# Expert down weights in whole rows, both column halves summed together, gathers in the transposes' PSUM bank

## The chip, the core and the metric

The kernel runs on one core of a Trainium2 chip. The metric is the device time of one execution in microseconds (us), lower is better. A core has TensorE (PE, with its weight loads listed as PEld), VectorE (DVE), ScalarE (ACT), GpSimd (POOL) and SyncE (SP), each with its own instruction stream, and 16 DMA engines that serve the transfers which SP mostly issues. TensorE writes its results to eight PSUM banks of 128 partitions by 512 fp32 numbers; the others read them there.

## What is computed

One layer of a hybrid encoder over 256 tokens of width 1024, all in fp32: a projection into three mixers and their gates, cross attention to 256 memory tokens, a mixture of 16 experts, and a final norm. The change lies in the mixture of experts, apart from the layout of one load of the memory. In short:

```
g_idx = top 1 of 4 groups;  e_idx = top 2 of the 4 experts in it;  comb = their weights
for e in range(16):
    a = silu(hf @ w_gate[e]) * (hf @ w_up[e])        # 1024 -> 512
    y = y + comb_dense[:, e:e + 1] * (a @ w_down[e]) # 512 -> 1024
x = x + y;  out = rmsnorm(x, g_final)
```

The cross attention sums over memory tokens, so their order has no effect on it as long as keys and values share it.

## The kernel before

The dense part (projection, mixers, branches, cross attention) takes up to about 270 us. After it each token is routed, and the 16 experts are worked off in one long loop, `for n in range(EXPERTS + 3)`, which is written out in the same form on PE, ACT and DVE. Each expert has room for 64 tokens (CAP); what exceeds that goes to a loop behind `If(over > 0)`, which is not entered with these inputs.

**Weights.** An expert has 2 MB each of gate, up and down weights. They come in chunks of 512 KB, two chunks a unit, in a fixed order (UNITS): for each n four units ("gu", n, q) of gate and up, and from n = 2 on two units of down weights of earlier experts. 38 chunk places (19 slots of a unit) in buffers that earlier stages have left are filled in rotation; SP waits for `spent` of the unit that held the place and issues the next load (L419). One unit, SOLO, has a place of its own. A gate or up chunk is read as 4 KB pieces. A down chunk is 256 rows by one half (512) of the columns, so that it is read as 2 KB pieces.

**PE at step n.** `gate_up_at(n, q)` for q = 0 to 3 (L1858 gate, L1859 up) multiplies the expert's 64 gathered tokens by 256 rows of weights; gate and up run side by side in two column halves of the array. Experts n and n+1 make a pair p. Around it stand the small jobs:
- `gather` (L1833): tokens of the next group are picked by a matmul with a 0/1 matrix, two blocks of 128 input columns at a time, in steps with n%4 of 2 and 3; ACT and DVE copy the result out (`cols_out`; they count `cols_even` and `cols_odd`).
- `act_T` (L1865, even n) and `sel_T` (L1841, L1845, odd n): transposes of the pair's activations and of its selection matrix, both in bank 2; ACT copies them out (L840, counted by `act_cols`; L845 and L846, counted by `sel_cols`).
- `down` (L1876): the pair's activations times one column half of its down weights, two experts side by side, into bank 1. Even n has half 0 of a pair, odd n half 1.
- `y_hi` (ACT, L857) and `y_lo` (DVE, L1408) split the weighted result of `down` into a rounded part and its rest, in one buffer each.
- `scatter` (L1884): four matmuls add both parts of one half to the tokens' rows in banks 4 to 7.

Half h of pair p is multiplied at n = 2p+2+h and scattered at n+1, after the transpose and before the next `down`. The last expert pair's second half has its own code (`down_last` L1901, `scatter_last` L1913). After that come the sums of squares (ACT, L904), the gain (DVE, L1461), the scale and the stores.

PE, ACT and DVE each follow their own written order, and SP the order of UNITS. No scheduler moves anything.

Of the kernel before, what the change touches and what calls it, by code (L numbers as in the profile page):

```python
# [93 lines left out]
def expert_units(lag):  # L94

    out = []
    for n in range(EXPERTS + lag):
        if n < EXPERTS:
            out += [("gu", n, q) for q in range(4)]
        if n >= lag:  # L100
            out += [("down", n - lag, j) for j in range(2)]
    return out
# [6 lines left out]
               + [("down", k, j) for k in (2 * p, 2 * p + 1) for j in range(2)]]  # L109
SOLO = UNIT["gu", 2, 3]  # L110
# [20 lines left out]
def program(nc, a, out):  # L131
    ctx = ExitStack()
    with ctx:
# [248 lines left out]
        def _(sp):  # L382
# [26 lines left out]
            def load_chunk(slot, c, units):  # L409
# [11 lines left out]
            for n, (name, c, src, kn, cols) in enumerate(CHUNK):  # L421
# [21 lines left out]
                if n == LAST["v"]:  # L443
                    sp.wait_ge(s_("cols_pe"), COLS["h"] + 4)
                    sp.dma_start(hm[:, :, :], a["mem"][0].rearrange("(t p) d -> p t d", p=P)).then_inc(mem_in, 16)
# [45 lines left out]
            sp.dma_start(g_fin, a["g_final"].partition_broadcast(P)).then_inc(s_("gfinal_in"), 16)  # L491
# [16 lines left out]
        def _(g):  # L508
# [3 lines left out]
            def link(ins):  # L512
# [8 lines left out]
                            pattern=[[-1, P]], channel_multiplier=1).then_inc(s_("ident_set"), 1)  # L521
# [47 lines left out]
        def _(act):  # L569
            act.dma_start(g_rows[:, :], a["g_mix"][0].rearrange("(k p) -> k p", p=P)).then_inc(s_("gmix_in"), 16)  # L570
# [88 lines left out]
            for n in range(CHUNKS):  # L659
# [3 lines left out]
                if n == LAST["k"] + 2:  # L663
                    act.wait_ge(s_("rows_in"), 16 * (len(ROWS) + 3))
                    act.activation(da[:, 0:8], a_log, ACT.Exp).then_inc(s_("a_exp"), 1)
                    act.wait_ge(s_("lam_dots"), 2)
                    act.activation(lam[:, 2:4], lam[:, 0:2], ACT.Exp).then_inc(s_("lam_exp"), 1)
# [9 lines left out]
                if name == "bcd":  # L677
# [4 lines left out]
                    act.activation(sp_e, sp_z, ACT.Exp, scale=-1.0).then_inc(s_("dt_exp"), 1)  # L682
                if n == FIRST["bcd"] + 1:
                    act.wait_ge(s_("consts_set"), 1)
# [4 lines left out]
                if n == LAST["bcd"] + 1:  # L689
                    act.wait_ge(s_("early_T"), 2)  # L690
# [162 lines left out]

            def y_hi(p, src, weights, units):
                act.wait_ge(s_("combs_ready"), weights)
                act.wait_ge(spent, units)
                act.activation(yh[:, :], src[:, :], ACT.Copy, scale=combs[:, p % 2:p % 2 + 1]).then_inc(s_("y_hi"), 1)  # L857
# [13 lines left out]
            for n in range(EXPERTS + 2):  # L871
                g, e, p = n // PER, n % PER, n // 2 - 1
                if n == PER:
                    act.wait_ge(s_("overflow_ready"), 1)
                    over = act.value_load(overflow[0:1, 1:2], min_val=0, max_val=1)
                if n < EXPERTS:
                    silu(gate_bank(n), n, UNIT["gu", n, 3] + 1)
                if e >= 2 and g + 1 < GROUPS:
                    cols_out(g + 1, 2 * (e - 2), bank[3], 4 * (g + 1) + 2 * (e - 2) + 1)
# [4 lines left out]
                if 2 <= n <= EXPERTS:  # L884
# [3 lines left out]
            with act.If(over > 0):  # L888
                with act.Fori(0, ROUNDS) as r:
                    for g in range(GROUPS):  # L890
                        for j in (0, 2):
                            cols_out(g, j, bank[3], r * EXPERTS + EXPERTS + 4 * g + j + 1)
                        for p in (2 * g, 2 * g + 1):
# [4 lines left out]
                            for half in range(2):  # L898
                                y_hi(p, bank[1], r * PAIRS + PAIRS + p + 1, r * PASS + PASS + 12 * p + 8 + 2 * half + 2)
# [17 lines left out]
        def _(dve):  # L917
# [21 lines left out]
            for t in range(T):  # L939
# [3 lines left out]
                if t == 0:  # L943
                    dve.wait_ge(s_("g_cols_pe"), 1)
# [47 lines left out]
            def softplus_begin():  # L992

                dve.wait_ge(s_("dt_exp"), 1)
# [12 lines left out]
            def softplus_end():  # L1007
# [4 lines left out]
                dve.wait_ge(s_("a_exp"), 1)  # L1012
# [52 lines left out]
            for n in range(CHUNKS):  # L1065
# [9 lines left out]
                if n == LAST["k"] + 1:  # L1075
                    dve.wait_ge(s_("early_T"), 1)
                    dve.tensor_copy(vecT[:, :], pO[:, 0:50]).then_inc(s_("vecT_ready"), 1)
                if n == 5:

                    dve.wait_ge(s_("consts_set"), 1)  # L1080
# [11 lines left out]
                if n == LAST["k"] + 2:  # L1092
# [6 lines left out]
                    dve.wait_ge(s_("lam_exp"), 1)  # L1099
# [310 lines left out]

            dve.wait_ge(s_("ranks_pe"), 1)
# [9 lines left out]
            for n in range(EXPERTS + 2):  # L1421
# [4 lines left out]
                if n == PER:  # L1426
                    dve.wait_ge(s_("overflow_ready"), 1)
                    over = dve.value_load(overflow[0:1, 1:2], min_val=0, max_val=1)
                if e == 1 and g + 1 < GROUPS:
# [5 lines left out]
                if e >= 2 and g + 1 < GROUPS:  # L1435
                    cols_out(g + 1, 2 * (e - 2) + 1, bank[3], 4 * (g + 1) + 2 * (e - 2) + 2)
                if 2 <= n <= EXPERTS:
                    y_lo(yl[:, :], yh[:, :], p, bank[1][:, :], n - 1)
# [601 lines left out]
```

## Time and profile before

| | |
|---|---|
| time, median of 3 runs (lowest, highest) | 506.68 us (505.97, 506.74) |
| span of the profiled execution, first to last instruction | 504.1 us |
| what lies around the span, median less span | 2.6 us |
| PE busy, share of the span | 489.8 us, 97% |
| ACT busy, DVE busy | 196.6 us (39%), 249.4 us (49%) |
| DMA moved | 149.28 MB, mean 296 GB/s |

The profile's page gives only the span of the profiled execution, so the 2.6 us is the difference to the median of the plain runs. PE busy counts each matmul to its modelled end, so 97% does not mean that it could not be closer packed. A fp32 matmul appears as two records. Times within the trace count from the span's start. The expert loop runs from about 284 to 494 us.

### The profile page before, as it was taken

The numbers are of one execution on the slowest core, as the hardware profiler recorded it, in microseconds if no ns is written. First come the engines' busy times: TensorE is split into PE (matmuls) and PEld (weight loads), VectorE is DVE, ScalarE is ACT, GpSimd is POOL, SyncE is SP. The second block draws the span as 40 slices with busy tenths as digits, with TensorE's granted clock in tenths as the row PEclk, the third lists the DMA queues.
The fourth block names the chain that finished last, engine by engine and source line by source line (L and its number), as shares of the span: only waits on it lengthen the run. The fifth ranks groups of instructions, "written<-read, shape, count | busy, mean of one in ns | idle before, by whom it ended". The sixth has DMA issues, their size and how long they took to land.

```text
span 504.1 us, 7151 instructions
## 1 busy us (share of the span) xinstructions
PE 489.8 (97%) x2784; PEld 333.7 (66%) x2784; DVE 249.4 (49%) x469; ACT 196.6 (39%) x353; POOL 15.7 (3%) x30
## 2 busy tenths in 40 slices
PE   8999999999999999999999999999999999999993
PEld 8998998788888888878998534433443344433331
DVE  3764787988788689976664621111111111111113
ACT  5464667557626555345674211111211121111113
POOL 2000000000120000000100000000000000000000
PEclk9999999999999999999999999999999999999998
DMA  7797675543456448986799799999999999999992
GB/s 254 240 324 212 206 236 182 167 151 114 129 172 202 155 132 226 381 309 210 280 406 402 279 409 403 399 400 400 403 404 400 399 400 405 403 401 399 399 364 89
DMA packets 68026, 149.28 MB, mean 296 GB/s; under 512 B 8790, under 2 KB 15124, under 8 KB 67988
## 3 DMA queue, kind: packets, MB, share of 16 engines
q1 hardware_dynamic: 67684, 148.24, 81.0%
q8 instruction: 24, 0.39, 0.3%
q10 hardware_dynamic: 304, 0.53, 0.3%
q14 instruction: 14, 0.11, 0.1%
HBM read 147.69 MB, written 1.05 MB: 295 GB/s over the span
## 4 chain that ended last, share of the span: by engine, by line
PE 51%; issue 45%; DVE 2%; ACT 1%; POOL 0%; POOLq 0%; DVEq 0%; ACTq 0%
PE bank L1480 14%; PE bank L1481 14%; PE bank L1482 14%; PE bank L1487 2%; PE bank L1503 1%; PE bank L1591 1%; PE bank L1614 1%; PE bank L1587 1%; DVE al L957 1%; PE bank L1753 0%; PE bank L1736 0%; ACT ah L593 0%; PE bank L1776 0%; PE bank L1705 0%; PE bank L1745 0%
## 5 line engine op out<-in xcount | busy, mean ns | idle before, releaser
L971 DVE TENSOR_TENSOR wl<-raw,wh 128x1024 fp32r<-128x1024 f32 (+1 forms) x80 | 94.2, 1197 | 31.8 <-ACT wh L593 30.2
L593 ACT ACTIVATE wh<-raw 128x1024 fp32r<-128x1024 f32 (+1 forms) x80 | 81.5, 1041 | 55.7 <-PE bank L1482 40.3
L1480 PE MATMUL bank<-wh,ah 128*128 128x512 f32 (+2 forms) x248 | 95.1, 384 | 0.8 <-issue 0.8
L1481 PE MATMUL bank<-wl,ah 128*128 128x512 f32 (+2 forms) x248 | 93.3, 376 | 0.0
L1482 PE MATMUL bank<-wh,al 128*128 128x512 f32 (+2 forms) x248 | 93.3, 376 | 0.0
L1480 PEld LDWEIGHTS bank<-wh,ah 128*128 128x128 f32 x248 | 46.7, 188 | 9.3 <-issue 1.3
L1482 PEld LDWEIGHTS bank<-wh,al 128*128 128x128 f32 x248 | 46.6, 188 | 8.6
L1481 PEld LDWEIGHTS bank<-wl,ah 128*128 128x128 f32 x248 | 46.7, 188 | 7.8
L1480 PE MATMUL bank<-ah,wh 128*128 128x256 f32 x160 | 45.6, 285 | 0.6 <-DVE wl L971 0.4
L1481 PE MATMUL bank<-al,wh 128*128 128x256 f32 x160 | 45.3, 283 | 0.0
L1482 PE MATMUL bank<-ah,wl 128*128 128x256 f32 x160 | 45.3, 283 | 0.0
L1408 DVE SCALAR_TENSOR_TENSOR y_lo<-bank,ant,y_hi 128x512 fp32r<-128x512 f32 x15 | 11.3, 751 | 64.4 <-ACT y_hi L857 64.4
L857 ACT ACTIVATE y_hi<-bank,ant 128x512 fp32r<-128x512 f32 x15 | 10.3, 687 | 67.5 <-PE bank L1876 67.5
L1480 PEld LDWEIGHTS bank<-ah,wh 128*128 128x128 f32 x160 | 30.7, 192 | 1.0 <-issue 0.9
L1481 PEld LDWEIGHTS bank<-al,wh 128*128 128x128 f32 x160 | 30.7, 192 | 0.1
L1482 PEld LDWEIGHTS bank<-ah,wl 128*128 128x128 f32 x160 | 30.7, 192 | 0.0
L1403 DVE TENSOR_TENSOR kT<-bank,kT 64x512 f32<-64x512 f32 x8 | 5.5, 688 | 48.7 <-ACT kT L852 48.7
L1403 DVE TENSOR_TENSOR normg<-bank,normg 64x512 f32<-64x512 f32 x8 | 5.5, 688 | 43.0 <-ACT normg L852 43.0
L852 ACT ACTIVATE kT<-bank 64x512 f32<-64x512 f32 x8 | 4.7, 593 | 49.3 <-PE bank L1859 49.3
L852 ACT ACTIVATE normg<-bank 64x512 f32<-64x512 f32 x8 | 4.7, 591 | 48.8 <-PE bank L1859 48.8
L1859 PE MATMUL bank<-wh_raw,expert_cols 128*64 128x512 f32 x52 | 23.6, 592 | 0.0
L1858 PE MATMUL bank<-wl_raw,expert_cols 128*64 128x512 f32 x48 | 21.7, 592 | 0.0
(372 smaller groups left out, 910.1 us busy)
## 6 DMA issues: line engine op xcount, KB each, us to landing
raw<-in_w_in SPq DMA_DIRECT2D x48, 512.0 KB, 5.0
wh_raw<-in_w_exp_up SPq DMA_DIRECT2D x13, 512.0 KB, 12.3
raw<-in_w_branch SPq DMA_DIRECT2D x12, 512.0 KB, 4.2
wl_raw<-in_w_exp_gate SPq DMA_DIRECT2D x12, 512.0 KB, 11.3
gates<-in_w_exp_gate SPq DMA_DIRECT2D x11, 512.0 KB, 11.1
raw<-in_w_exp_up SPq DMA_DIRECT2D x11, 512.0 KB, 12.5
gates<-in_w_exp_down SPq DMA_DIRECT2D x10, 512.0 KB, 10.6
gates<-in_w_exp_up SPq DMA_DIRECT2D x9, 512.0 KB, 11.1
```

The source lines that it names most:

```text
L593: act.activation(dst, src, ACT.Copy, scale=scale).then_inc(done, 1)
L852: act.activation(act_pair[n // 2 % 2][row_half[n % 2], :], src[r, :], ACT.Silu).then_inc(s_("gate_silu"), 1)
L857: act.activation(yh[:, :], src[:, :], ACT.Copy, scale=combs[:, p % 2:p % 2 + 1]).then_inc(s_("y_hi"), 1)
L971: dve.tensor_tensor(wl[:, n % RING, 0:sz], raw[:, n % RING, 0:sz], wh[:, n % RING, 0:sz].bitcast(F32), ALU.subtract)\
L1403: dve.tensor_tensor(rows, src[r, :], rows, ALU.mult).then_inc(s_("act_rows"), 1)
L1408: dve.scalar_tensor_tensor(out=dst, in0=src, scalar=combs[:, p % 2:p % 2 + 1], in1=hi.bitcast(F32), op0=ALU.mult, op1=ALU.subtract).then_i ...
L1480: pe.matmul(dst, st[0], mv[0], start=start, stop=False, skip_group_check=True)
L1481: pe.matmul(dst, st[0], mv[1], start=False, stop=False, skip_group_check=True)
L1482: return pe.matmul(dst, st[1], mv[0], start=False, stop=stop, skip_group_check=True)
L1487: pe.matmul(dst[:, 0:P], ident[:, :], ident[:, :], start=True, stop=True)
L1858: pe.matmul(dst[gate, :], st, gw[:, kk, :], start=(kt == 0), stop=(kt == KD - 1), skip_group_check=True)
L1859: mm = pe.matmul(dst[up, :], st, uw[:, kk, :], start=(kt == 0), stop=(kt == KD - 1), skip_group_check=True)
```

## The change

1. **Down weights in whole rows.** For the pairs p = 0 to 6 a unit ("rows", p, kt) holds, for both experts of the pair, 128 rows by all 1024 columns: a chunk has 4 KB pieces. There are four such units a pair, two at even and two at odd n, in the places where the "down" units stood. The last pair (experts 14 and 15) keeps the "down" units.
2. **Both halves at once.** `down_rows(kt)` multiplies block kt of the activations by both column halves, into banks 1 and 3 (`y_bank`). kt 0 and 1 come at even n, 2 and 3 at odd n, so that both halves of the pair are complete at the end of the odd step.
3. **Scatters.** Both scatters of a pair move to the next even step: half 0 between `gate_up_at(n, 1)` and `gate_up_at(n, 2)`, half 1 behind `act_T`. ACT's `y_hi_second` waits until scatter 0 is done, since there is one y buffer. Odd steps have no scatter, except for the last pair's.
4. **Gathers** use bank 2 instead of bank 3 (now taken). The first of a step moves to between q = 1 and q = 2; the transposes wait until it is copied out; the second waits for `sel_cols` (odd n) or `act_cols` (even n) instead of `cols_even`.
5. **Small things.** The memory rows are loaded as 8 KB a partition; SOLO is ("gu", 2, 1) instead of ("gu", 2, 3); several semaphores with the same order of events are merged into one; one unused increment is dropped.

The core of the diff, with the new function:

```diff
-        if n >= lag:
+        if lag <= n < EXPERTS:
+            out += [("rows", (n - lag) // 2, 2 * ((n - lag) % 2) + j) for j in range(2)]
+        if n >= EXPERTS:
             out += [("down", n - lag, j) for j in range(2)]
...
+                elif what == "rows":
+                    src = a["w_exp_down"][0, 2 * n + c % 2][P * j:P * j + P, :]
...
+            def y_hi_second(p, scattered):
+                act.wait_ge(s_("scatter_pe"), scattered)
+                scaled_hi(p, y_bank[1])
...
+            y_bank = (bank[1], bank[3])
+            def down_rows(kt, fill):
+                slot, times = fill
+                pe.wait_ge(*landed(slot, times))
+                for half, dst in enumerate(y_bank):
+                    for i in range(2):
+                        mm = pe.matmul(dst[row_half[i], :], aT[:, kt, row_half[i]], HOMES[2 * slot + i][0][:, 512 * half:512 * half + 512],
+                                       start=(kt == 0), stop=(kt == 3), skip_group_check=True)
+                mm.then_inc(spent, 1)
...
+                if n % 2 == 0 and 4 <= n <= EXPERTS:
+                    scatter(p - 1, 0)
                 if fetches:
                     pe.wait_ge(s_("sel_ready"), g + 2)
                     pe.wait_ge(s_("cols_odd"), 2 * g + e)
-                    gather(g + 1, 2 * (e - 2), bank[3])
+                    if n % 2 == 0:
+                        pe.wait_ge(s_("sel_cols"), p + 1)
+                    gather(g + 1, 2 * (e - 2), bank[2])
+                gate_up_at(n, 2)
+                gate_up_at(n, 3)
+                if fetches:
+                    pe.wait_ge(s_("cols_even"), 2 * (g + 1) + e - 1)
...
-                    pe.wait_ge(s_("y_lo"), k + 1)
-                    scatter(k // 2, k % 2)
+                if n % 2 == 0 and 4 <= n <= EXPERTS:
+                    scatter(p - 1, 1)
...
                 if fetches:
-                    pe.wait_ge(s_("cols_even"), 2 * (g + 1) + e - 1)
-                    gather(g + 1, 2 * (e - 2) + 1, bank[3])
-                if 2 <= n <= EXPERTS:
+                    if n % 2:
+                        pe.wait_ge(s_("sel_cols"), n // 2 + 1)
+                    else:
+                        pe.wait_ge(s_("act_cols"), p + 1)
+                    gather(g + 1, 2 * (e - 2) + 1, bank[2])
+                if 2 <= n < EXPERTS:
                     pe.wait_ge(s_("act_cols"), p + 1)
-                    if n > 2:
-                        pe.wait_ge(s_("y_lo"), n - 2)
+                    for kt in range(2 * (n % 2), 2 * (n % 2) + 2):
+                        down_rows(kt, fill_of("rows", p, kt))
+                if n == EXPERTS:
+                    pe.wait_ge(s_("act_cols"), p + 1)
                     for j in range(2):
                         down(bank[1], j, fill_of("down", n - 2, j))
```

What it does to PE's order shows at two places. The first is PE at the end of step 3 (odd, with gathers). Before, from the selection's transposes (L1841, L1845) over the scatter (L1884) and the gather (L1833) to the first down matmul (L1876):

```order
L1841 MATMUL bank<-ident,sel 128x128 [waits act_cols]
L1841 MATMUL bank<-ident,sel 128x128
L1845 MATMUL bank<-ant,sel 64x1 x4
L1884 MATMUL bank<-y_hi,selT 128x512 [waits y_lo,sel_cols]
L1884 MATMUL bank<-y_lo,selT 128x512
L1884 MATMUL bank<-y_hi,selT 128x512
L1884 MATMUL bank<-y_lo,selT 128x512
L1833 MATMUL bank<-sel,rows_hi 128x256 [waits cols_even]
```

The same place of the changed kernel (its L1861, L1865 are the transposes, L1853 the gather, L1908 the new down matmul):

```order
L1861 MATMUL bank<-ident,sel 128x128 [waits act_cols,cols_even]
L1861 MATMUL bank<-ident,sel 128x128
L1865 MATMUL bank<-ant,sel 64x1 x4
L1853 MATMUL bank<-sel,rows_hi 128x256 [waits sel_cols]
```

The scatter between transpose and gather is gone, and the gather now waits for the copy of the transpose directly ahead of it.

The second place is PE at the border of steps 15 and 16: the last down matmuls of pair 6, and what follows up to those of pair 7 (L1876 before). Before:

```order
L1876 MATMUL bank<-wl_raw,pr 64x512
L1876 MATMUL bank<-wh_raw,pr 64x512
L1865 MATMUL bank<-ident,kT 128x128 [waits sel_cols,act_rows]
L1865 MATMUL bank<-ident,kT 128x128 x3
L1884 MATMUL bank<-y_hi,selT 128x512 [waits y_lo,sel_cols]
L1884 MATMUL bank<-y_lo,selT 128x512
L1884 MATMUL bank<-y_hi,selT 128x512
L1884 MATMUL bank<-y_lo,selT 128x512
L1876 MATMUL bank<-wl_raw,pr 64x512 [waits expert_unit_arrived_15,y_lo,act_cols]
```

In the changed kernel (L1908 new down matmul, L1917 scatter, L1885 transposes of the activations, L1896 the unchanged down matmul):

```order
L1908 MATMUL bank<-wh_raw,pr 64x512
L1917 MATMUL bank<-y_hi,selT 128x512 [waits y_lo]
L1917 MATMUL bank<-y_lo,selT 128x512
L1917 MATMUL bank<-y_hi,selT 128x512
L1917 MATMUL bank<-y_lo,selT 128x512
L1885 MATMUL bank<-ident,kT 128x128 [waits sel_cols,act_rows]
L1885 MATMUL bank<-ident,kT 128x128 x3
L1917 MATMUL bank<-y_hi,selT 128x512 [waits y_lo]
L1917 MATMUL bank<-y_lo,selT 128x512
L1917 MATMUL bank<-y_hi,selT 128x512
L1917 MATMUL bank<-y_lo,selT 128x512
L1896 MATMUL bank<-wl_raw,pr 64x512 [waits expert_unit_arrived_15,act_cols]
```

There are two scatters where there was one, each behind a wait for its own y_lo, and the first has nothing between itself and the down matmuls that it depends on.

## Rows read from the trace of the kernel before

**Rows 1.** The page: span, and PE's busy tenths in 40 slices.
```profile
span 504.1 us, 7151 instructions
...
PE   8999999999999999999999999999999999999993
```

**Rows 2.** Stretch: its us; busy PE, PEld, DVE, ACT, POOL; clock; DMA share; GB/s.
```profile
300.00:482.00 182.00, 181.51 (x930) 75.19 (x928) 26.54 (x42) 29.93 (x63) 0.00 (x0) 1.00 1.04 401
```

**Rows 3.** Waits from 300 us on: total us, times, longest.
```profile
PEld bank L1901 <- DMA x<-in_w_exp_down: 0.8, 1, 0.8
```

**Rows 4.** PE from 488.7 us: start us, us, operation, shape, count.
```profile
488.73 0.59 PE L1876 MATMUL bank<-al_raw,pr 128*64 128x512 f32 x1
...
489.26 0.43 PE L1901 MATMUL bank<-gates,pr 128*64 128x256 f32 x1
...
489.96 0.38 PE L1901 MATMUL bank<-gates,pr 128*64 128x256 f32 x1
...
490.18 0.38 PE L1901 MATMUL bank<-gates,pr 128*64 128x256 f32 x1
```

**Rows 5.** DMA packets from 434 to 438 us.
```profile
DMA packets 447, 1.63 MB, mean 409 GB/s; under 512 B 48, under 2 KB 48, under 8 KB 447
```

**Rows 6.** DMA packets from 476 to 480 us.
```profile
DMA packets 805, 1.55 MB, mean 388 GB/s; under 512 B 48, under 2 KB 48, under 8 KB 805
```

**Rows 7.** PE, end of an odd step without gathers (n = 5).
```profile
347.32 0.59 PE L1858 MATMUL bank<-ah_raw,expert_cols 128*64 128x512 f32 x1
...
347.75 0.59 PE L1858 MATMUL bank<-ah_raw,expert_cols 128*64 128x512 f32 x1
...
348.28 0.44 PE L1841 MATMUL bank<-ident,sel 128*128 128x128 f32 x2
...
348.98 0.50 PE L1884 MATMUL bank<-y_hi,selT 128*128 128x512 f32 x1
...
350.10 0.64 PE L1876 MATMUL bank<-qT,pr 128*64 128x512 f32 x1
...
350.58 0.59 PE L1876 MATMUL bank<-qT,pr 128*64 128x512 f32 x1
```

**Rows 8.** PE, scatter and second gather of an odd step with gathers (n = 3).
```profile
323.79 0.50 PE L1884 MATMUL bank<-y_hi,selT 128*128 128x512 f32 x1
...
324.82 0.40 PE L1833 MATMUL bank<-sel,rows_hi 128*128 128x256 f32 x2
```

**Rows 9.** PE and ACT at the selection's transpose of step 15.
```profile
477.39 0.44 PE L1841 MATMUL bank<-ident,sel 128*128 128x128 f32 x2
...
478.27 0.38 ACT L846 ACTIVATE selT<-bank 128x256 fp32r<-128x256 f32 x1
```

**Rows 10.** PE and ACT at the activations' transposes of steps 2 and 4.
```profile
309.38 0.60 PE L1865 MATMUL bank<-ident,normg 128*128 128x128 f32 x4
...
310.47 0.51 PE L1833 MATMUL bank<-sel,rows_hi 128*128 128x256 f32 x2 [0.49 <-ACT expert_cols L833]
...
336.32 0.66 PE L1865 MATMUL bank<-ident,kT 128*128 128x128 f32 x4
...
337.06 0.60 ACT L840 ACTIVATE pr<-bank 128x512 f32<-128x512 f32 x1
```

**Rows 11.** PE, ACT and DVE from 482 us: the border of steps 15 and 16.
```profile
482.27 0.59 PE L1876 MATMUL bank<-wl_raw,pr 128*64 128x512 f32 x1
...
482.97 0.69 ACT L857 ACTIVATE y_hi<-bank,ant 128x512 fp32r<-128x512 f32 x1 [4.32 <-PE bank L1876]
...
483.69 0.75 DVE L1408 SCALAR_TENSOR_TENSOR y_lo<-bank,ant,y_hi 128x512 fp32r<-128x512 f32 x1 [4.87 <-ACT y_hi L857]
484.59 0.47 PE L1884 MATMUL bank<-y_hi,selT 128*128 128x512 f32 x1 [1.14 <-DVE y_lo L1408]
...
485.36 0.39 PE L1884 MATMUL bank<-y_lo,selT 128*128 128x512 f32 x1
485.68 0.64 PE L1876 MATMUL bank<-wl_raw,pr 128*64 128x512 f32 x1
```

More of the change, by code:

```diff
@@ L108 @@
 SPILL_UNITS = [u for p in range(PAIRS) for u in [("gu", n, q) for n in (2 * p, 2 * p + 1) for q in range(4)]
-               + [("down", k, j) for k in (2 * p, 2 * p + 1) for j in range(2)]]
-SOLO = UNIT["gu", 2, 3]
+               + [("rows", p, kt) for kt in range(4)]]
+SOLO = UNIT["gu", 2, 1]
 ORDER = [u for u in range(PASS) if u != SOLO]
@@ L883, in _ @@
                     sel_cols(n // 2, n // 2 + 1)
-                if 2 <= n <= EXPERTS:
+                if n % 2 and 3 <= n < EXPERTS:
+                    y_hi(p, y_bank[0], p + 1, UNIT["rows", p, 3] + 1)
+                if n == EXPERTS:
                     y_hi(p, bank[1], p + 1, UNIT["down", n - 2, 1] + 1)
@@ L897, in _ @@
                             sel_cols(p, r * PAIRS + PAIRS + p + 1)
-                            for half in range(2):
-                                y_hi(p, bank[1], r * PAIRS + PAIRS + p + 1, r * PASS + PASS + 12 * p + 8 + 2 * half + 2)
+                            y_hi(p, y_bank[0], r * PAIRS + PAIRS + p + 1, r * PASS + PASS + 12 * p + 12)
+                            y_hi_second(p, r * (T * EXPERTS) + T * (EXPERTS + 2 * p + 1))
                 act.wait_ge(s_("scatter_pe"), T * EXPERTS * (ROUNDS + 1))
@@ L1455, in _ @@
                             for half in range(2):
-                                y_lo(yl[:, :], yh[:, :], p, bank[1][:, :], r * EXPERTS + EXPERTS + 2 * p + half + 2)
+                                y_lo(yl[:, :], yh[:, :], p, y_bank[half][:, :], r * EXPERTS + EXPERTS + 2 * p + half + 2)
             def gained(half, t):
@@ L1878, in down, with scatter @@
                 mm.then_inc(spent, 1)
-            def scatter(p, half):
+            y_bank = (bank[1], bank[3])
+            def down_rows(kt, fill):
[6 more added lines that the diff above has]
+                mm.then_inc(spent, 1)
+            def scatter(p, half, before=0):
+                pe.wait_ge(s_("y_lo"), before + 2 * p + half + 1)
                 for t in range(T):
@@ L2010, in _ @@
                             pe.wait_ge(s_("sel_cols"), r * PAIRS + PAIRS + p + 1)
+                            for kt in range(4):
+                                down_rows(kt, spill_fill(12 * p + 8 + kt, r))
                             for half in range(2):
-                                for j in range(2):
-                                    down(bank[1], j, spill_fill(12 * p + 8 + 2 * half + j, r))
-                                pe.wait_ge(s_("y_lo"), r * EXPERTS + EXPERTS + 2 * p + half + 2)
-                                scatter(p, half)
+                                scatter(p, half, r * EXPERTS + EXPERTS + 1)
 _INS = ["x", "mem", "w_in", "b_gate", "lam_q1", "lam_k1", "lam_q2", "lam_k2", "attn_subln_g", "rel_bias_table",
```

70 lines of the change are left out of this document (37 added, 33 removed).

## The prediction

> **What bounds the kernel now.** I read the page first. The span is 504.1 us and PE is busy in every slice but the last few us [rows 1], so the question for the expert loop (284 to 494 us) is whether PE works there or waits for weights while it looks busy. The table by stretch answers half of it: in the 182 us from 300 to 482 PE is busy for 181.5 us, at a clock of 1.00 (the 2.4 GHz level), and the DMA engines are busy all the time too, share 1.04 at 401 GB/s [rows 2]. Both look saturated, and only one can set the time. The waits tell which: PE waits for a weight chunk nowhere until 489 us, and the largest wait is 0.8 us [rows 3]. Even that one is smaller than it reads. The matmul ahead starts at 488.73, a step takes 0.43 us (347.32 to 347.75 [rows 7]), so PE is free at 489.16 and starts at 489.26 [rows 4]. Leaving this kind of matmul costs 0.10 us anyway (below). The chunk arrives just in time. So the loop is PE's: its matmuls stand 0.43 us apart without holes, the transfers keep up and are level with it at the very end. What is added to PE's stream in the loop lengthens the run one for one. What makes the transfers quicker has nothing left to shorten.
>
> **Down weights in whole rows.** The two windows of packets show what pieces of 4 KB and of 2 KB bring. From 434 to 438 us, 447 packets carry 1.63 MB at 409 GB/s. From 476 to 480 us, 805 packets carry 1.55 MB at 388 GB/s [rows 5, 6]. A unit of 1.05 MB takes 1.05/0.409 = 2.56 us instead of 1.05/0.388 = 2.70 us. 28 units (7 pairs by 4) land 28 x 0.14 = 3.9 us earlier in all. On PE's clock this is worth only the two places at which it is level with the transfers, 0.1 us each at most. I take -0.1 us.
> The Trainium skill (Perfetto Trace Analysis, "DMA Optimizations") says that batching small transfers from 2 KB to 4 KB or 8 KB can dramatically improve throughput, and names it the primary step where a kernel is DMA-bound. Here the rows give 5%, and the kernel isn't DMA-bound; by that rule the change would gain, which is the third rival below.
>
> **The matmuls themselves.** `down_rows` has the same number of matmuls of the same shape as `down`: 8 for two units, in pairs side by side. 0 us. Its pairs alternate between banks 1 and 3. The row that bears on that is `down_last`, which goes over from bank 0 to bank 3 at 490.18, 0.22 us after 489.96 [rows 4]; a pass of 256 columns at 2.4 GHz is half a step of 0.43 us, so the switch costs nothing.
>
> **Scatters, moved.** I need the price of a scatter in different company. At the end of step 5 the last gate/up step starts at 347.75 and the transpose at 348.28, 0.53 us instead of 0.43: 0.10 us for leaving. The scatter starts at 348.98 and the first down matmul at 350.10: 1.12 us. The next is 0.48 us later: 0.05 us for entering [rows 7]. Ahead of a gather it is 324.82 - 323.79 = 1.03 us [rows 8].
> The Trainium skill (TensorEngine Tiling (Array Packing), "Key Properties") says that changing the tiling mode drains TensorE. Gate, up and down run in 128x64 tiles and the scatter in 128x128; the rows agree, with 0.15 us a round trip, and this rule speaks against a scatter in the middle of the gate/up run.
> - Put between q = 1 and q = 2 at n = 4, 6, ... 14: 6 x (0.10 + 1.12 + 0.05) = +7.6 us. Its y_lo is ready by then: down ends eight steps of 0.43 us, 3.4 us, earlier, and the chain needs 1.73 us (below).
> - Taken out at the odd steps: 5, 9, 13, 15 without gathers, 4 x 1.12 = -4.5 us; 3, 7, 11 with gathers, 3 x 1.03 = -3.1 us.
> The seventh scatter of half 0 goes to n = 16 and is priced in the tail. If a round trip of modes cost nothing the first term would be 0.9 us smaller, if it cost twice as much 0.9 us larger.
>
> **Gathers, moved.** The first gather of a step goes into the gate/up run. At n = 3, 7, 11 and 2 that is a further round trip, 4 x 0.15 = +0.6 us; at n = 6 and 10 it stands behind the scatter and adds none. The new waits are behind the transposes:
> - n = 3, 7, 11: the scatter no longer lies between sel_T and the gather, and the gather waits for ACT's copy of bank 2. In step 15, where ACT has nothing else, the transpose starts at 477.39 and the copy ends at 478.27 + 0.38 = 478.65 [rows 9], 1.26 us, and some 0.07 us pass until PE starts. What follows the transpose starts after 0.70 us now (348.28 to 348.98 [rows 7]). So 3 x (1.33 - 0.70) = +1.9 us. Behind the waiting gather stand down, the next gate/up steps, everything. Bounds: 0 if the copy ran beside the small matmuls, and 3 x 1.33 = 4 us if ACT comes later by another 0.7 us.
> - n = 2: from the transpose at 336.32 to the end of ACT's copy at 337.06 + 0.60 is 1.34 us, so the gather comes after 1.41 us. Today it waits for another copy, 309.38 to 310.47, 1.09 us [rows 10]. +0.3 us.
> - n = 6, 10: the transpose's four matmuls (0.66 us to their modelled end [rows 10]) and the scatter's 1.03 us lie between and cover the 1.41 us. 0 us, at most 0.3 us.
> The wait for `cols_even` ahead of the transposes has eight gate/up steps, 3.4 us, as its cover: 0 us. ACT and DVE are busy for 30 and 27 of 182 us [rows 2], so their other order costs nothing.
>
> **The tail.** Today the last down matmul of pair 6 starts at 482.27 and ends 0.59 us later, at 482.86. ACT's y_hi (0.69 us), DVE's y_lo (0.75 us) and the hand-overs bring the scatter to 484.59: 1.73 us, of which the transpose covers a part. Its last matmul starts at 485.36 and ends at 485.75, and down of pair 7 starts at 485.68 [rows 11]. In the changed order scatter 0 starts at the same 484.59, with nothing to cover the wait. ACT may form the second y only when it is done (one buffer): 485.75 + 1.73 = 487.48 for scatter 1. The transpose and its copy lie inside that. Then 1.09 us (484.59 to 485.68) until down: 488.57 instead of 485.68, +2.9 us. Lower bound +1.1 us, the extra scatter alone; upper bound +3.6 us with another ACT copy of 0.7 us in the chain. From there on all is as before.
>
> **The rest.** SOLO, the merged semaphores and the memory load (at a tenth of the span, where PE is busy at 9 tenths or more [rows 1]) come to 0 us; without that cover the one load of 1 MB could give or take 0.14 us by the two rates above.
>
> **Sum.** -0.1 + 7.6 - 4.5 - 3.1 + 0.6 + 1.9 + 0.3 + 2.9 = +5.6 us. On the profiled span that is 504.1 + 5.6 = 509.7 us, and with the 2.6 us around it 512.3 us, 1.1% above the median of 506.68.
>
> **Rivals.**
> 1. *The waits are covered.* If ACT's copies end in time and the tail costs only its scatter, 1.9 + 0.3 and 1.8 us go: 506.7 + 1.6 = 508.3 us; with one of the two 509 to 510.5 us. For it: ACT is idle for most of the time. Against it: each chain is read from rows in which ACT was idle too. Chance 0.20 for 508 to 510.5 us.
> 2. *Alternating banks cost a drain.* If each change between banks 1 and 3 cost a round trip of modes, 8 changes a pair by 7 pairs by 0.15 us = 8.4 us: 520.7 us. Against it: the change at 490.18 [rows 4]. Chance 0.04.
> 3. *The transfers set the time, and it gets faster.* If PE's close packing were the transfers' pace, the 3.9 us of earlier landings would count in full: 506.7 - 3.9 = 502.8 us. That is the rule of the Trainium skill above, as a result. It decides where PE stands still for a chunk before 489 us. For it: DMA share 1.04, and the arrivals level with PE at the end. Against it: not one wait for a chunk from 300 to 482 us, and steps of exactly 0.43 us, which are two passes of 512 columns at 2.4 GHz. Chance 0.06.
> 4. *The reordering comes out even*: scatters hide in holes that the records don't show. 506.7 us within 1 us, chance 0.06. Against it: 181.5 of 182 us busy.
>
> **Numbers.** The forecast (510.5 to 514 us) has 0.62, rival 1 0.20, rivals 2 to 4 0.16, and 0.02 stays for more waits than I see. What a measurement can tell from no change is 0.2%, 1 us. Faster: rival 3, 0.06. Same: rival 4, 0.06. Slower: 0.88. The range takes in rival 1 from 508.6 us up, and goes to 514.0 us, with 1 to 2 us for ACT coming later at gathers and tail; a little under 0.2 is left out.
>
> **What would show it.** PE's rows at n = 3, 7, 11 have a wait of the gather for ACT's selT copy of 0.6 us. From the last new down matmul to the down matmul of pair 7 there are 6.3 us instead of 3.4 us, with two waits for y_lo. An even step from n = 4 on is longer by 1.3 us, an odd step without gathers shorter by 1.1 us. `down_last` waits for no chunk. The windows with down chunks show 409 GB/s. I'd be wrong if PE had waits for chunks in the loop of before that its records hide, so that the even steps don't grow.

## The result, and the profile after

The changed kernel takes 512.50 us (median of 4 runs, 512.08 to 512.84). The kernel before took 506.33 us beside it (4 runs, 505.42 to 506.74). The ratio is 1.012, with a 95% interval of 1.0103 to 1.0137: 1.2% slower, by 6.2 us. The forecast was 512.3 us, 5.6 us above the kernel before.

First the page's span and PE's busy tenths, which answer to [rows 1].

```profile
span 510.3 us, 7132 instructions
...
PE   8999999999999999999999999999999999999972
```

The span is 6.2 us longer and PE is as full as before. The next view is the window of [rows 2] again, 300 to 482 us: busy PE, PEld, DVE, ACT and POOL, clock, DMA share, GB/s.

```profile
300.00:482.00 182.00, 179.64 (x904) 71.84 (x900) 25.10 (x40) 29.15 (x60) 0.00 (x0) 1.00 1.03 408
```

The transfers run at 408 instead of 401 GB/s, and PE is busy for 1.9 us less of the 182. The waits from 300 us on (total us, times, longest) say which holes. Only these rows of PE's matmuls are above 0.5 us in all, and none names a DMA; the wait for a chunk of [rows 3] is gone.

```profile
PE bank L1917 <- DVE y_lo L1425: 2.8, 2, 1.6
PE bank L1853 <- ACT selT L850: 1.6, 3, 0.5
PE bank L1853 <- ACT pr L844: 0.7, 1, 0.7
```

They are the three waits that the change was expected to bring: two scatters for y_lo in the tail, three gathers for ACT's copy of the selection, one gather (n = 2) for ACT's copy of the activations. Here is the second one in the changed kernel at n = 3, with start, duration, engine, line, operation, and the idle time with its releaser at the end.

```profile
323.62 0.44 PE L1861 MATMUL bank<-ident,sel 128*128 128x128 f32 x2
...
324.50 0.38 ACT L850 ACTIVATE selT<-bank 128x256 fp32r<-128x256 f32 x1
324.93 0.51 PE L1853 MATMUL bank<-sel,rows_hi 128*128 128x256 f32 x2 [0.55 <-ACT selT L850]
...
326.09 0.64 PE L1908 MATMUL bank<-gates,pr 128*64 128x512 f32 x1
```

From the transpose at 323.62 to the gather at 324.93 there are 1.31 us, forecast 1.33 from [rows 9]. The gather itself takes until 326.09, 1.16 us. Next the scatter in the middle of the gate/up run at n = 4.

```profile
332.58 0.59 PE L1878 MATMUL bank<-bgate,expert_cols 128*64 128x512 f32 x1
333.10 0.50 PE L1917 MATMUL bank<-y_hi,selT 128*128 128x512 f32 x1
...
333.67 0.39 PE L1917 MATMUL bank<-y_hi,selT 128*128 128x512 f32 x1
333.90 0.40 PE L1917 MATMUL bank<-y_lo,selT 128*128 128x512 f32 x1
334.23 0.64 PE L1878 MATMUL bank<-big,expert_cols 128*64 128x512 f32 x1
...
334.71 0.59 PE L1878 MATMUL bank<-big,expert_cols 128*64 128x512 f32 x1
```

The step before it lasts 0.52 us (332.58 to 333.10) instead of 0.43, the scatter 1.13 us (333.10 to 334.23), the step behind it 0.48 us. That is 1.13 + 0.09 + 0.05 = 1.27 us; 1.27 was forecast from [rows 7]. Last the tail, which answers to [rows 11]:

```profile
485.29 0.59 PE L1908 MATMUL bank<-wl_raw,pr 128*64 128x512 f32 x1
...
486.00 0.69 ACT L870 ACTIVATE y_hi<-bank,ant 128x512 fp32r<-128x512 f32 x1 [3.10 <-PE bank L1908]
486.72 0.75 DVE L1425 SCALAR_TENSOR_TENSOR y_lo<-bank,ant,y_hi 128x512 fp32r<-128x512 f32 x1 [3.65 <-ACT y_hi L870]
487.52 0.50 PE L1917 MATMUL bank<-y_hi,selT 128*128 128x512 f32 x1 [1.64 <-DVE y_lo L1425]
...
488.55 0.60 PE L1885 MATMUL bank<-ident,kT 128*128 128x128 f32 x4
488.75 0.69 ACT L870 ACTIVATE y_hi<-bank,ant 128x512 fp32r<-128x512 f32 x1 [2.07 <-PE bank L1917]
...
489.47 0.75 DVE L1425 SCALAR_TENSOR_TENSOR y_lo<-bank,ant,y_hi 128x512 fp32r<-128x512 f32 x1 [2.00 <-ACT y_hi L870]
490.28 0.50 PE L1917 MATMUL bank<-y_hi,selT 128*128 128x512 f32 x1 [1.13 <-DVE y_lo L1425]
...
491.41 0.64 PE L1896 MATMUL bank<-wl_raw,pr 128*64 128x512 f32 x1
```

Two chains of ACT, DVE and PE stand one behind the other, since ACT's second y_hi (488.75) may begin only when scatter 0 has read the one buffer. From the last `down_rows` matmul (485.29) to down of pair 7 (491.41) it is 6.12 us; before it was 485.68 - 482.27 = 3.41 us.

And the transfers? The same kind of window, of 1 us each, shows them ending. First the changed kernel:

```profile
487.00:488.00 1.00, 0.48 (x2) 0.43 (x3) 0.47 (x1) 0.00 (x0) 0.00 (x0) 1.00 0.24 98
488.00:489.00 1.00, 1.00 (x8) 0.74 (x6) 0.00 (x0) 0.25 (x1) 0.00 (x0) 1.00 0.01 4
```

and the kernel before, which has the same share four microseconds later:

```profile
491.00:492.00 1.00, 1.00 (x6) 0.67 (x4) 0.00 (x0) 0.00 (x0) 0.00 (x0) 1.00 0.26 104
492.00:493.00 1.00, 1.00 (x10) 0.52 (x10) 0.00 (x0) 0.00 (x0) 0.00 (x0) 1.00 0.03 12
```

So the whole rows did what they say: the weights are there 4 us earlier (3.9 us forecast). But the last chunk is used at 497.84 in the changed kernel and at 492.27 in the one before. What was just in time now lies there for ten microseconds.

**The balance by steps.** I cut both traces at the first gate/up matmul of each step. us from one cut to the next:

| step | before | after | difference | times | sum | forecast |
|---|---|---|---|---|---|---|
| even, 4 to 14 | 11.96 (13.95 at 6, 10) | 13.25 (15.24) | +1.29 | 6 | +7.7 | +7.6 |
| odd without gathers, 5, 9, 13, 15 | 12.27 | 11.05 | -1.22 | 4 | -4.9 | -4.5 |
| odd with gathers, 3, 7, 11 | 14.25 | 14.23 | -0.01 | 3 | 0.0 | -0.75 |
| 2 | 13.80 | 14.34 | +0.54 | 1 | +0.5 | +0.45 |
| tail, last down matmul of pair 6 to the last scatter | 12.17 | 14.73 | +2.56 | 1 | +2.6 | +2.8 |
| the loop | 210.27 | 216.16 | | | +5.9 | +5.6 |

The loop starts 0.3 us earlier (283.86 instead of 284.17), and the stores at the end take 0.7 us more (6.48 us instead of 5.79 from the last scaling to the end of the span); rounded, that makes up the span's +6.2 us. The last two lie outside the change to the loop and differ from one profiled execution to the next. From the start of the last scatter to the end of the span the twelve traces of this study have 9.7 to 10.6 us. The loop starts between 283.8 and 286.3 us, though ahead of it only the load of the memory differs from the kernel before, and in the experiments nothing. The granted clock accounts for part of that. In the traces of before, changed, 1, 3 and 8 it is 1.00 from 275 to 280 us, and the loop starts at 283.8 to 284.2 us. In those of 4, 5, 6, 7 and 10 it is 0.66 there, and the loop starts at 284.3 to 284.8 us. In that of 9 it is 0.50, and still 0.88 in the 5 us behind (start 285.98). That of 2 has 0.68 and also 1.3 us less of busy PE in the first 100 us (start 286.29). That is why I compare lengths of the loop: from the first gate/up matmul of n = 0 to the start of the last scatter.

### The profile page after: what moved, and what is told of

Read it like the earlier page. It is cut to its first block, busy times and chain, and to the rows that moved or that the text cites. A ratio compares the mean times of both kernels' runs of the same rounds, so it can differ in the third digit from the quotient of the medians.

```text
span 510.3 us, 7132 instructions
## 1 busy us (share of the span) xinstructions
PE 491.8 (96%) x2784; PEld 332.1 (65%) x2784; DVE 249.5 (49%) x469; ACT 197.3 (39%) x353; POOL 15.7 (3%) x30
## 3 DMA queue, kind: packets, MB, share of 16 engines
HBM read 147.69 MB, written 1.05 MB: 291 GB/s over the span
## 4 chain that ended last, share of the span: by engine, by line
PE 47%; issue 46%; DVE 5%; ACT 1%; POOL 0%; POOLq 0%; DVEq 0%; ACTq 0%
PE bank L1501 13%; PE bank L1502 12%; PE bank L1503 12%; PE bank L1508 1%; DVE wl L988 1%; PE bank L1524 1%; DVE gates L1263 1%; PE bank L1612 1%; PE bank L1635 1%; PE bank L1608 1%; DVE al L974 1%; ACT wh L597 0%; PE bank L1773 0%; PE bank L1756 0%; ACT ah L597 0%
## 5 line engine op out<-in xcount | busy, mean ns | idle before, releaser
L837 ACT ACTIVATE expert_cols<-bank,g_pairs 128x256 f32<-128x256 f32 x16 | 6.7, 471 | 37.9 <-PE bank L1853 34.9
```

Source lines behind the costliest of these rows:

```text
L837: ins = act.activation(cols[:, g % 2, kt, :], src[:, 256 * i:256 * i + 256], ACT.Copy, scale=g_pairs[:, kt:kt + 1])
```

## The experiments

All times are medians. Beside the experiments the kernel before gave 506.5 to 506.8 us, and each ratio is to the kernel before as it was timed beside that kernel.

| kernel | us | ratio to before (95%) | loop, us |
|---|---|---|---|
| before | 506.33 | 1 | 210.27 |
| changed | 512.50 | 1.012 (1.0103 to 1.0137) | 216.16 |
| 1 changed, 2 KB pieces | 512.57 | 1.0119 (1.0094 to 1.0144) | 216.25 |
| 2 scatter cut in two | 514.46 | 1.0149 (1.0127 to 1.0172) | 218.21 |
| 3 gather behind down | 511.78 | 1.0108 (1.0087 to 1.0130) | 214.49 |
| 4 two y buffers | 508.98 | 1.0053 (1.0035 to 1.0070) | 212.76 |
| 5 both, 3 and 4 | 507.15 | 1.0007 (0.9993 to 1.0020) | 211.01 |
| 6 before, lean scatters | 506.05 | 0.9988 (0.9972 to 1.0005) | 210.12 |
| 7 changed, lean scatters | 506.00 | 0.9994 (0.9972 to 1.0016) | 208.71 |
| 8 lean, 2 KB pieces | 507.94 | 1.0023 (1.0006 to 1.0039) | 212.88 |
| 9 gathers in one block | 505.03 | 0.9967 (0.9951 to 0.9982) | 207.99 |
| 10 as 9, 2 KB pieces | 509.31 | 1.0050 (1.0033 to 1.0067) | 213.58 |

### 1. The changed order with pieces of 2 KB

```diff
-                    src = a["w_exp_down"][0, 2 * n + c % 2][P * j:P * j + P, :]
+                    h = slice(512 * (c % 2), 512 * (c % 2) + 512)
+                    dst = dst.rearrange("p (i n) -> p i n", i=2)
+                    src = a["w_exp_down"][0, 2 * n:2 * n + 2, P * j:P * j + P, h].rearrange("i p n -> p i n")
...
-                        mm = pe.matmul(dst[row_half[i], :], aT[:, kt, row_half[i]], HOMES[2 * slot + i][0][:, 512 * half:512 * half + 512],
+                        mm = pe.matmul(dst[row_half[i], :], aT[:, kt, row_half[i]], HOMES[2 * slot + half][0][:, 512 * i:512 * i + 512],
```

> The changed order with down weights in 2 KB pieces again (a chunk holds one column half of both experts of the pair; all else as changed). Theory (TensorE's own stream sets the time, the piece size has nothing to shorten): 512.5 us, within 0.5 us of the changed kernel; the last down chunks land about 4 us later than in the changed kernel, still before they are used. Rival (the transfers set the time, whole rows bring 3.9 us and the new order costs more than 6 us): about 516.4 us, with TensorE waiting for chunks.

Measured: 512.57 us, the changed kernel's time within 0.1 us, and the loop is 0.1 us longer. The transfers end at about 492 us and the last chunk is used at 498.19, so there is still no wait for one. In this kernel whole rows are worth nothing that can be measured, and the 6 us come from the rest of the change.

### 2. The scatter inside the gate/up run, cut in two

```diff
                 if n % 2 == 0 and 4 <= n <= EXPERTS:
-                    scatter(p - 1, 0)
+                    scatter(p - 1, 0, ts=range(1))
...
                 gate_up_at(n, 2)
+                if n % 2 == 0 and 4 <= n <= EXPERTS:
+                    scatter(p - 1, 0, ts=range(1, T))
                 gate_up_at(n, 3)
```

> The changed kernel with the scatter in the gate/up run cut in two: token block 0 after q = 1, block 1 after q = 2, at n = 4, 6, ... 14. The same matmuls, one more change from 128x64 to 128x128 tiles and back at six steps. Theory (a round trip of modes costs about 0.2 us here: 0.10 leaving, 0.05 entering, and the scatter's own first matmul 0.34 instead of 0.23): 6 x 0.15 to 6 x 0.26, +0.9 to +1.6 us, 513.4 to 514.1 us. Rival (a change of modes costs nothing, only the moved waits cost): 512.5 us, as the changed kernel.

Measured: 514.46 us, 2.0 us above the changed kernel, and a loop longer by 2.05 us: 0.34 us for each of the six extra trips into the other tiling mode and back. That is above the 0.9 to 1.6 us expected, so a trip had been priced too low. The trace at n = 4 shows where they lie.

```profile
335.53 0.50 PE L1917 MATMUL bank<-y_hi,selT 128*128 128x512 f32 x1
335.87 0.39 PE L1917 MATMUL bank<-y_lo,selT 128*128 128x512 f32 x1
336.20 0.64 PE L1879 MATMUL bank<-conv_raw,expert_cols 128*64 128x512 f32 x1
336.68 0.59 PE L1879 MATMUL bank<-conv_raw,expert_cols 128*64 128x512 f32 x1
...
337.54 0.59 PE L1879 MATMUL bank<-conv_raw,expert_cols 128*64 128x512 f32 x1
338.06 0.50 PE L1917 MATMUL bank<-y_hi,selT 128*128 128x512 f32 x1
```

A scatter's matmul in the middle of its block takes 0.23 us (333.67 to 333.90 above). The first of a block takes 0.34 us, the last 0.33, the first gate/up step behind it 0.48 instead of 0.43, the last one ahead 0.52: 0.11 + 0.10 + 0.05 + 0.09 = 0.35 us. The forecast counted 0.15 us of this as the trip and had the other 0.2 us inside the scatter's own 1.12 us, so its term for moved scatters was right. Where a trip is added or removed alone, the whole 0.35 us counts.

### 3. The second gather of n = 3, 7, 11 behind the down matmuls

```diff
-                if fetches:
-                    if n % 2:
-                        pe.wait_ge(s_("sel_cols"), n // 2 + 1)
...
                     for kt in range(2 * (n % 2), 2 * (n % 2) + 2):
                         down_rows(kt, fill_of("rows", p, kt))
+                if fetches and n % 2:
+                    pe.wait_ge(s_("sel_cols"), n // 2 + 1)
+                    gather(g + 1, 2 * (e - 2) + 1, bank[2])
```

> The changed kernel with the second gather of n = 3, 7, 11 behind the down matmuls instead of between the selection's transposes and them, so that 3.5 us of down cover ACT's copy. Theory (the shared bank 2 costs 0.7 us at each of the three): -2.1 us, with up to 0.3 us given back for the gather's own change of modes: 510.4 to 510.7 us. Rival (the gather's wait only takes time that some later wait would take): 512.5 us.

Measured: the three waits for ACT's selT copy are gone from the trace, and the loop is shorter by 1.67 us, 0.56 each. That is a little less than the 1.8 to 2.1 us expected. An odd step with gathers is 0.61 us shorter (13.62 instead of 14.23), and the even step behind it 0.05 us longer at n = 4, 8 and 12. By the times it is only 0.7 us (511.78 against 512.50, above the 510.4 to 510.7 us expected), and the two intervals overlap widely, so the times alone decide nothing here. The same edit made on top of experiment 4 does: 508.98 to 507.15 us, 1.8 us, and 1.75 us of the loop (experiment 5).

### 4. Two buffers for y, both scatters in one place

```diff
-RAWX = 38
+RAWX = 36
...
+        yh2, yl2 = (over_("x", f"y2_{part}", [P, 512], F32R, skip=4096 + 2048 * j) for j, part in enumerate(("hi", "lo")))
...
-                if n % 2 == 0 and 4 <= n <= EXPERTS:
-                    scatter(p - 1, 0)
...
                 if n % 2 == 0 and 4 <= n <= EXPERTS:
+                    scatter(p - 1, 0)
                     scatter(p - 1, 1)
```

> The changed kernel with the two y buffers of e5 alone, the gathers as changed: both scatters of a pair together behind act_T, 18 slots. Theory: -0.9 to -1.5 us for six scatters out of the gate/up run, +0.3 us for the gathers of n = 6 and 10 that stand there alone, -1.8 us at the end: 509.5 to 510.1 us. Rival (the single y buffer costs nothing, its waits are covered): 512.5 us.

The second buffer takes the place of one chunk slot (RAWX). Measured: 508.98 us, 3.5 us below the changed kernel, and 3.4 us of the loop. The time is half a microsecond below the range expected, again because a trip had been priced at 0.15 to 0.26 us. An even step without gathers has lost one trip (12.89 instead of 13.25 us, four of them, 1.4 us). At n = 6 and 10 the first gather still breaks the run, so they lose 0.1 us each. The tail has one chain instead of two and is 1.8 us shorter.

### 5. Both

The edits of 3 and 4 together.

> The gather of e3 and two y buffers: y of the second half is formed right behind the first, both scatters stand together behind act_T, none in the gate/up run (the second buffer takes the place of one of 19 chunk slots). Theory: e3's -1.9 us; six scatters less in the gate/up run, -0.9 to -1.5 us, with +0.3 us for two gathers that now stand there alone; at the end scatter 1 follows scatter 0 without its own 1.7 us wait, -1.8 us. Sum -4.3 to -4.9 us: 507.6 to 508.2 us, and not faster than the kernel before, since all that is left of the change on TensorE is the first gathers in the gate/up run and one wait at n = 2. Rival (18 slots are too few, or the single buffer cost nothing): 510.5 us or more, with waits for chunks.

Measured: 507.15 us, half a microsecond below the range expected and in time not to be told from the kernel before, with a loop that is 0.7 us longer. The tail in this kernel:

```profile
484.23 1.41 DVE L1425 SCALAR_TENSOR_TENSOR y_lo<-bank,ant,y_hi 128x512 fp32r<-128x512 f32 x2 [3.65 <-ACT y_hi L871]
...
485.04 0.50 PE L1917 MATMUL bank<-y_hi,selT 128*128 128x512 f32 x1 [1.05 <-DVE y_lo L1425]
```

One wait of 1.05 us is left of the 2.8 us. So most of the changed kernel's loss can be taken back by undoing its waits and trips, and the prices add up. Experiment 4 alone took 3.40 us off the loop (1.6 us at the even steps, 1.8 us in the tail) and experiment 3 alone 1.67 us, 5.07 us together. Both at once take off 5.15 of the 5.9 us.

### 6 to 8. PE's stream made shorter: who is next?

The same edit in the kernel before, in the changed one, and in the changed one with pieces of 2 KB. It leaves out all of y_lo and all but 64 of the 512 columns in each of the 15 full scatters, so these kernels do not compute the layer.

```diff
-                    for part in (yh, yl):
-                        mm = pe.matmul(bank[4 + 2 * t + half][:, :], selT[:, p % 2, t, :], part[:, :], start=False, stop=True,
+                    for part in (yh,):
+                        mm = pe.matmul(bank[4 + 2 * t + half][:, 0:64], selT[:, p % 2, t, :], part[:, 0:64], start=False, stop=True,
```

> The kernel before with lean scatters: of each of the 15 full scatters only y_hi and only 64 of 512 columns are added (two short matmuls instead of four long ones; most of the experts' contribution is left out). TensorE has some 10 us less to do in the loop. Theory (TensorE sets the time, but the transfers are level with it at the end: the last chunk lands at 492 us in the trace of before): it gains at most 0.5 us, 505.8 to 506.3 us, and TensorE now waits for chunks at the end. Rival (the transfers have room): 496 to 498 us.

> The changed kernel with the same lean scatters. The last chunk lands at 487.6 us there, and is used at 497.8 us. Theory: TensorE's 10 us less can be had down to the transfers' end, so the last down_last starts at 488 us instead of 497.8: -9 to -10 us, 502.5 to 503.5 us, which is where whole rows show their worth. Rival (the piece size does nothing for the end): as l3, about 507 us.

> The changed order with 2 KB pieces (e1) and the same lean scatters. Theory: the last chunk lands at about 492 us as in the kernel before, so the gain stops there: 506 to 507.5 us, about 4 us above l2. Rival (the landings follow from the order of work, not from the piece size): as l2, about 503 us.

Measured in the kernel before: 506.05 us, nothing gained. Its waits show where the time of the 15 scatters went:

```profile
PE bank L1876 <- ACT pr L840: 2.4, 4, 0.6
...
PE bank L1901 <- DMA consts<-in_w_exp_down: 1.7, 1, 1.7
...
PE bank L1858 <- DMA wh_raw<-in_w_exp_up: 1.2, 2, 0.6
...
PE bank L1858 <- DMA al_raw<-in_w_exp_up: 0.7, 1, 0.7
PE bank L1858 <- DMA raw<-in_w_exp_up: 0.6, 1, 0.6
```

The first row is no chunk. At n = 4, 8, 12 and 14 the scatter had covered ACT's copy of the activations, and without it PE waits for that copy, so a step at n = 4, 8 or 12 gets only 0.11 us shorter. By the start of n = 14 the loop has gained 4.4 us. The other rows are chunks that PE now waits for, all from the end of n = 14 on, and from the start of n = 14 to the last scatter the loop is 4.3 us longer than before. What PE had gained it loses again to late chunks: at its end the kernel before sits on both limits at once.

Measured in the changed kernel: 506.00 us. It gains 6.5 us (7.5 us of the loop) and waits for no chunk, which confirms that transfers aren't its limit. But 502.5 to 503.5 us was expected, so this one missed. The rows at n = 4 say why:

```profile
337.90 0.66 PE L1885 MATMUL bank<-ident,kT 128*128 128x128 f32 x4
...
338.31 0.39 PE L1917 MATMUL bank<-y_hi,selT 128*128 128x64 f32 x2
338.64 0.60 ACT L844 ACTIVATE pr<-bank 128x512 f32<-128x512 f32 x1
...
339.29 0.64 PE L1908 MATMUL bank<-gain_a,pr 128*64 128x512 f32 x1 [0.59 <-ACT pr L844]
```

The scatter between the transpose and the down matmuls had covered ACT's copy of the activations. With the scatter gone PE waits 0.59 us for that copy, and of 1.11 us only 0.13 are saved (0.98 us from 338.31 to 339.29). I had counted those six scatters in full, and the kernel before shows the same cover.

With pieces of 2 KB: 507.94 us, 1.9 us above that, where about 4 us and 506 to 507.5 us were expected. The transfers are late here (a wait of 0.7 us for a chunk is in its trace). The loop is 4.2 us longer than in experiment 7, but 2.8 us of that come from a tail at a lower clock, told of at the end. So this kernel alone does not give the price of the pieces. Experiments 9 and 10 do.

### 9 and 10. All gathers of a group in one block, and the same with pieces of 2 KB

On top of experiment 5, the four gathers of the next group stand at n = 2, 6, 10 behind the transpose, three ahead of the two scatters and one behind them, in four banks. None is left in a gate/up run.

```diff
-                if fetches:
-                    pe.wait_ge(s_("sel_ready"), g + 2)
...
-                    gather(g + 1, 2 * (e - 2), bank[2])
...
+                if fetches:
+                    pe.wait_ge(s_("sel_ready"), g + 2)
+                    if p:
+                        pe.wait_ge(s_("y_lo"), 2 * p)
+                    gather(g + 1, 0, bank[1])
+                    gather(g + 1, 1, bank[3])
+                    pe.wait_ge(s_("act_rows"), n + 1)
+                    gather(g + 1, 2, bank[0])
```

> Two y buffers as in the kernel with both scatters behind act_T, and all four gathers of the next group stand in one block at n = 2, 6, 10, behind act_T: three gathers, both scatters, the fourth gather, then down_rows. No gather is left in a gate/up run. Against the kernel with both scatters behind act_T (507.15 us, last chunk used at 493.54 us) three round trips of modes a group go, 9 in all at 0.24 to 0.36 us = 2.2 to 3.2 us, and at n = 2 the gathers cover the wait for act_cols, 1.0 us. Theory (TensorE's stream sets the end as long as the transfers keep ahead): 503.7 to 505 us, about 0.4% under the kernel before, and faster than both kernels; the last chunk, used at about 490.5 us, just keeps ahead (it landed at 490.7). Rival (the transfers are level already and give nothing more): 505.5 to 507 us, with waits for chunks in the last ten us.

> As the kernel with the gathers in one block, but a down chunk is one column half of both experts again, in pieces of 2 KB. Theory: with pieces of 2 KB the units land 3 to 4 us later at the end, and here TensorE's stream is short enough that this counts: 506 to 508 us, with waits for chunks of several us after 470 us. So whole rows pay nothing in the changed kernel but 2 to 4 us here. Rival (the size of the pieces does not matter, as it did not in the changed kernel): the same time as the kernel with whole rows, within 0.7 us, without such waits.

Measured: 505.03 us for the block, 0.33% below the kernel before (interval 0.18% to 0.49%), the fastest kernel of the study. It is just above the 503.7 to 505 us expected, and part of the rival is true as well: PE has taken the transfers' lead away and waits for them again. The row that shows it:

```profile
478.57 0.59 PE L1910 MATMUL bank<-gates,pr 128*64 128x512 f32 x1
...
479.74 0.64 PE L1910 MATMUL bank<-zs,pr 128*64 128x512 f32 x1 [0.54 <-DMA o_rows<-in_w_exp_down]
```

A step of 0.43 us has become one of 1.17 us, and the gate/up run ahead of it lasts 7.31 us instead of 6.97, both for chunks. From the first gate/up matmul of n = 15 to the last scatter it takes 24.70 us instead of the 23.53 us of experiment 5, so about 1.2 us of what PE's order gives are lost to this.

With pieces of 2 KB the same kernel takes 509.31 us, 4.3 us more and above the 506 to 508 us expected, and PE waits seven times for a chunk. Three of the rows:

```profile
PE bank L1882 <- DMA wh_raw<-in_w_exp_up: 1.3, 2, 0.6
...
PE bank L1912 <- DMA o_rows<-in_w_exp_down: 0.7, 1, 0.7
PE bank L1882 <- DMA gates<-in_w_exp_up: 0.6, 1, 0.6
```

The waits read as 4.4 us in all (three more rows of 0.6 us like the last are left out), and the loop is 5.6 us longer. The windows of DMA show the same shift: in the block kernel the share is 0.46 from 490 to 491 us, with 2 KB pieces it is 0.35 from 493 to 494 us.

```profile
493.00:494.00 1.00, 1.00 (x12) 0.68 (x10) 0.00 (x0) 0.69 (x1) 0.00 (x0) 1.00 0.35 139
```

So the same edit, whole rows, is worth 0.1 us in the changed order, which is within the noise, and 4.3 us in this one. The rival, that pieces don't matter, holds only as long as PE's stream is the longer one.

## Why the prediction was right

**PE bounds the loop, and what is added there counts one for one.** Right. The loop grew by 5.9 us where 5.6 were summed, and experiments 2 to 5 moved the time each in the direction expected, though 2, 4 and 5 by more and 3 by less than their ranges. The total of 512.3 us came out nearer than the working deserves: the forecast was +5.6 us on 506.68 us, measured are +6.2 us on 506.33 us.

**Whole rows bring 3.9 us that nobody uses.** Right, and shown from both sides: experiment 1 (nothing lost without them), experiments 9 and 10 (4.3 us once PE is quick enough). The third rival, the transfers set the time, fell with experiment 1. By the rule of the Trainium skill (Perfetto Trace Analysis, "DMA Optimizations") on batching 2 KB into 4 KB the change would have gained. The condition that the rule names, a kernel that is DMA-bound, is what decides: the gain is 0.1 us without it and 4.3 us with it. The rate behaves as in [rows 5, 6]. From 440 to 444 us the kernel before has 651 packets at 396 GB/s, a mixture of both sizes, and the changed one 451 packets at 411 GB/s; from 476 to 480 us, where the last pair still has pieces of 2 KB, both stand at 388 GB/s.

**Scatters moved into the gate/up run, +7.6 us.** +7.7 us. The rule of the Trainium skill (TensorEngine Tiling (Array Packing), "Key Properties") that a change of the tiling mode drains TensorE agrees with the 0.35 us a trip of experiment 2. The 0.15 us of the forecast were the part outside the scatter; its own block holds 0.2 us more.

**Scatters taken out, -4.5 and -3.1 us.** At steps without gathers 1.22 us went instead of 1.12, as the transpose is followed more closely (0.62 instead of 0.70 us) when down comes behind it: -4.9 us, a term sized 0.4 us too small.

**Odd steps with gathers, -0.75 us in all.** Wrong by 0.75 us; they came out at zero. The wait was right (1.31 us for 1.33), but two prices were low. The second gather took 1.05 us behind a scatter in the same mode and takes 1.16 us behind a wait, and the first one costs 0.24 us more inside the run than at its end, where 0.15 were put. With the 0.4 us above and the tail's 0.2 us below it cancels but for 0.15 us, which is luck: the sum is better than its terms.

**The tail, +2.9 us.** 2.71 us to down of pair 7, then 0.15 us less up to the last scatter. The scatters' second chain was right in kind and place. The scatter's first block was 1.03 us, as the transpose behind it is in the same mode.

**The alternating banks cost nothing.** Right: the steps of `down_rows` are 0.43 us apart (484.43, 484.86, 485.29 in the changed kernel's trace). The second rival fell with that.

**The rivals on covered waits.** All three kinds of wait are in the trace at about the lengths forecast (0.55 us for selT, 0.7 us at n = 2, two for y_lo), so the first rival fell; the fourth, no difference, too.

What isn't settled: the 0.7 us more of the stores in one profiled execution, and why the clock ahead of the loop is lower in some of the traces. The first is inside what single executions differ by. Nor was the changed SOLO unit or the merging of the semaphores tried by itself; the steps and waits above make up the loop's 5.9 us without them.

## What to carry to other kernels

Before making a resource faster, ask how much later it would have to be before anything waits for it. Bigger pieces brought the weights 4 us earlier, and their worth was 0.1 or 4.3 us, decided by the order of PE's work alone. An order that mixes small matmuls of another tiling mode into a long run pays for each trip (0.35 us here), and for each wait that had work of the same engine as its cover; all gathers in one block shortened the loop by 3.0 us (211.01 to 207.99). And an instruction that looks like pure cost may be the cover of a wait: made short, it lets the wait appear (0.98 of 1.11 us stayed here).

## What the runs showed of the hardware

A full trip from the 128x64 tiles to 128x128 and back costs 0.35 us, of which more than half lies inside the short block (its first and last matmul take 0.34 and 0.33 us instead of 0.23).

In the trace of experiment 8 the clock fell. Its windows (busy PE, PEld, DVE, ACT, POOL, clock, DMA share, GB/s):

```profile
478.00:480.00 2.00, 1.30 (x8) 0.24 (x6) 0.00 (x0) 0.00 (x0) 0.00 (x0) 1.00 1.06 389
480.00:482.00 2.00, 1.87 (x8) 0.41 (x8) 0.00 (x0) 0.02 (x1) 0.00 (x0) 1.00 1.05 385
482.00:484.00 2.00, 0.50 (x4) 0.50 (x5) 0.75 (x1) 0.71 (x2) 0.00 (x0) 1.00 1.05 387
484.00:486.00 2.00, 0.93 (x6) 0.66 (x4) 0.75 (x1) 1.12 (x2) 0.00 (x0) 0.72 1.05 387
486.00:488.00 2.00, 2.00 (x7) 0.73 (x8) 0.00 (x0) 0.00 (x0) 0.00 (x0) 0.50 1.05 387
```

PE had been busy for 1.30, 1.87, 0.50 and 0.93 us of two, waiting for a chunk in the first and for y_lo in the last two. Then the granted clock stood at 0.50, the 1.2 GHz level, until 491 us. The eight steps of down took 6.27 us instead of 3.48, 2.8 us lost, though no wait is among them. The nearest comparison is experiment 7, the same kernel with whole rows, with the same two waits for y_lo and none for a chunk. PE is busy there for 1.67, 0.70 and 0.92 us of two from 480 to 486 us, and the clock stays at 1.00. That the late chunk made the difference is not shown: it is one execution of each, and experiment 10 has a late chunk and a wait for y_lo (1.32 us of two from 482 us, 0.95 from 486 us) with the clock at 1.00 from 474 to 496 us. What is shown is the price, 2.8 us for eight steps.
